# The recurrent branch of a two-layer block: second token tile mirrored, one stationary tile per head and level

**Profiler page.** One profiled execution on the slowest core, in us unless ns is written; L12 is line 12 of the kernel. 1 busy time (PEld: TensorE's weight loads), 2 busy tenths in 40 slices (PEclk: granted clock), 3 DMA queues, 4 the chain that ended last, 5 costly groups with the idle time before them and its releaser, 6 DMA issues.

```text
span 2819.5 us, 42108 instructions
## 1 busy us (share of the span) xinstructions
PE 2795.2 (99%) x16770; PEld 2458.0 (87%) x16770; DVE 1877.0 (67%) x2055; ACT 1258.6 (45%) x1185; POOL 63.6 (2%) x113
## 2 busy tenths in 40 slices
PE   8999999999999999999999999999999999999998
PEld 7888888888889988888888888888888888888997
DVE  8575655676565688877777455675555766766686
ACT  6454456633454445544444333443334345443542
POOL 0000000000000000000000000000000000000100
PEclk9999999999999999999999999999999999999999
DMA  7664434555446555554555555554554466556863
GB/s 264 229 220 158 158 141 158 176 177 177 172 178 240 209 210 192 185 187 183 189 181 192 213 195 190 203 187 180 190 182 168 169 212 201 194 191 224 286 221 135
DMA packets 95440, 544.22 MB, mean 193 GB/s; under 512 B 11325, under 2 KB 25790, under 8 KB 35296
## 3 DMA queue, kind: packets, MB, share of 16 engines
q1 hardware_dynamic: 86096, 511.01, 50.8%
q0 software_dynamic: 9232, 31.57, 3.1%
HBM read 523.57 MB, written 23.04 MB: 194 GB/s over the span
## 4 chain that ended last, share of the span: by engine, by line
PE 97%; DVE 1%; ACT 1%; DMA 1%; SPq 0%; issue 0%; DVEq 0%
PE gemm L534 48%; PE gemm L537 24%; PE mix L534 7%; PE mix L537 3%; PE gemm L529 2%; PE gemm L527 2%; PE gemm L528 2%; PE mix L529 1%; PE mix L527 1%; PE mix L528 1%; PE mix L813 1%; PE mix L632 1%; DMA raw<-wstream 1%; DVE wlo L1492 0%; PE mix L958 0%; PE mix L725 0%
## 5 line engine op out<-in xcount | busy, mean ns | idle before, releaser
L534 PE MATMUL gemm<-HX,whi 128*128 128x512 f32 x5504 | 1937.2, 399 | 1.9 <-DVE wlo L1492 0.7
L537 PE MATMUL gemm<-HX,wlo 128*128 128x256 f32 x5504 | 1486.9, 280 | 0.0
L1031 ACT ACTIVATE whi<-raw 128x2048 fp32r<-128x2048 f32 x467 | 893.3, 1914 | 1293.9 <-DMA raw<-wstream 1291.6
L1492 DVE TENSOR_TENSOR wlo<-raw,whi 128x2048 fp32r<-128x2048 f32 x466 | 1066.5, 2289 | 325.5 <-ACT whi L1031 324.5
L534 PEld LDWEIGHTS gemm<-HX,whi 128*128 128x128 f32 x5504 | 1017.7, 188 | 226.5 <-issue 4.7
L537 PEld LDWEIGHTS gemm<-HX,wlo 128*128 128x128 f32 x5504 | 1038.9, 189 | 28.8 <-issue 0.5
L1517 DVE TENSOR_REDUCE arena<-gemm 128x256 f32<-128x512 f32 (+1 forms) x169 | 116.5, 690 | 300.3 <-PE gemm L534 299.9
L534 PE MATMUL mix<-ACTX,whi 128*128 (+1 forms) x528 | 189.9, 399 | 0.0
L537 PE MATMUL mix<-ACTX,wlo 128*128 (+1 forms) x528 | 146.3, 281 | 0.0
L534 PE MATMUL mix<-UX,whi 128*128 128x512 f32 x352 | 124.3, 399 | 1.7 <-DVE wlo L1492 1.7
L534 PEld LDWEIGHTS mix<-ACTX,whi 128*128 128x128 f32 x528 | 98.5, 188 | 23.8
(11 more groups left out here) (376 smaller groups left out, 2396.3 us busy)
## 6 DMA issues: line engine op xcount, KB each, us to landing
raw<-wstream SPq DMA_DIRECT2D x467, 1024.0 KB, 4.8
scratch<-gate_scratch POOLq DMA_DIRECT2D x12, 512.0 KB, 5.6
gate_scratch<-scratch SPq DMA_DIRECT2D x32, 128.0 KB, 4.6
GL<-gate_scratch POOLq DMA_DIRECT2D x8, 512.0 KB, 5.3
gate_scratch<-arena SPq DMA_DIRECT2D x32, 128.0 KB, 4.6
bias_scratch<-row_scratch POOLq DMA_DIRECT2D x21, 192.0 KB, 5.3
raw<-wstream SPq DMA_DIRECT2D x12, 256.0 KB, 8.0
btile<-bias_scratch POOLq DMA_DIRECT2D x21, 128.0 KB, 2.4
```

The source lines that it names most:

```text
L534: return pe.matmul(bank.rearrange("p (c t) -> p c t", c=2), whi[slot][:, w], mx, start=first, stop=last)
L537: return pe.matmul(bank[:, 0:T], wlo[slot][:, w], mh, start=False, stop=False)
L1031: f(whi[slot][:, :], raw[slot][:, :], ACT.Copy).then_inc(s["hi_ready"], 1)
L1492: tt(wlo[slot][:, :], raw[slot][:, :], whi[slot][:, :].bitcast(F32), ALU.subtract).then_inc(s["lo_ready"], 1)
```

**Timings so far.**

| what | value |
|---|---|
| median of 3 runs | 2821.14 us |
| the profiled execution's own time, its span | 2821.26 us, 2819.5 us |
| busy: TensorE, VectorE, ScalarE | 2795.2, 1877.0, 1258.6 us (99%, 67%, 45% of the span) |
| chain that ended last | TensorE 97%, VectorE 1%, ScalarE 1%, DMA 1% |
| DMA over the span | 193 GB/s mean |
| granted TensorE clock | 0.998 of full speed |

**Task.**

```python
def hgrn2(q, f_pre, inp, g_out, lb, norm_gain):
    ...
    log_f = jnp.logaddexp(jnp.log(lb), jnp.log1p(-lb) + jax.nn.log_sigmoid(f_pre))
    k = (1.0 - lb) * jax.nn.sigmoid(-f_pre)
    ...
    def step(S, xs_c):
        qq, kk, vv, lf = xs_c
        b = jnp.cumsum(lf, axis=2)
        decay = jnp.exp(jnp.where(tri[:, :, None], b[:, :, :, None, :] - b[:, :, None, :, :], -jnp.inf))
        a = jnp.einsum('bhtd,bhsd,bhtsd->bhts', qq, kk, decay)
        o = jnp.einsum('bhts,bhse->bhte', a, vv) + jnp.einsum('bhtd,bhde->bhte', qq * jnp.exp(b), S)
        ...
    gate = jax.nn.sigmoid(g_out.astype(jnp.float32).reshape(B, T, H, HG_DV))
    return (rmsnorm(o, norm_gain) * gate).reshape(B, T, H * HG_DV)
```

**Patch.** The second token tile of each head is stored with its tokens in reverse order (queries, keys, forget factors, values), and turned back when the result is copied out. Seen in storage order, the first halves of one tile then lie where the second halves of the other lie. Thus one tile of 128 columns per head (KS) holds the keys of both token tiles, and another (QS) the queries of both; one matmul per head gives the scores of both token tiles, on both sides of the diagonal. At the end the two triangles are taken apart. The diagonal is no longer read off 16 matmuls: queries times keys are multiplied element by element on VectorE and summed over the partitions by 4 matmuls with a tile of ones, 512 columns wide.

```diff
 C_ID = C_EPS + 1
 C_NEGGE, C_NEG1, C_LE, C_SBM = (C_ID + i * P for i in range(1, 5))
 C_HGM = C_SBM + SEG
-C_ROW = C_HGM + 7 * P
+C_GT = C_HGM + 7 * P
+C_ROW = C_GT + P
 N_CONST = C_ROW + 1
...
         def tiles(a, b):
             return A[:, a:b, :].rearrange("p a t -> p (a t)")
+        def heads_of(view, t):
+            v = view.rearrange("p (h t) -> p h t", t=T)
+            return v[:, :, T - 1:P - 1:-1] if t else v[:, :, 0:P]
+        def by_head(view):
+            return view.rearrange("p (h t) -> p h t", t=P)
+        HALF = HEADS * P
+        HK, HQ, HF = tiles(28, 36), tiles(12, 20), tiles(36, 44)
+        KS, QS = tiles(52, 56), tiles(56, 60)
+        AA0, AA1 = tiles(8, 12), SCR[:, 2048:3072]
+        def pattern(view, start, *dims):
+            return bass.AP(view.tensor, view.offset + start, [view.ap[0]] + [list(d) for d in dims])
+        def firsts(view, m):
+            return pattern(view, 0, (HALF + m, 2), (2 * m, HALF // (2 * m)), (1, m))
+        def seconds(view, m):
+            return pattern(view, m, (HALF - m, 2), (2 * m, HALF // (2 * m)), (1, m))
+        def seams(m):
+            return pattern(HF, m - 1, (HALF + 1, 2), (2 * m, HALF // (2 * m)), (0, m))
+        def ks(m):
+            return pattern(KS, 0, (m, 2), (2 * m, HALF // (2 * m)), (1, m))
+        def qs(m):
+            return pattern(QS, m, (-m, 2), (2 * m, HALF // (2 * m)), (1, m))
         Y_ORDER = (0, 3, 2, 1)
...
             ins.then_inc(s["hgv_t"], 1)
             advance(1)
             pe.wait_ge(s["hgv_done"], 1)
-            pe.wait_ge(s["hg_k"], 1)
-            for i in range(2 * HEADS):
-                h, t = i // 2, slice((i % 2) * P, (i % 2) * P + P)
-                ins = pe.matmul(M[:, i // 4, (i % 4) * P:(i % 4) * P + P], A[:, 28 + h, t], A[:, 44 + h, t], start=True, stop=True)
-            ins.then_inc(s["hg_s"], 1)
             for lv in range(8):
-                advance(HG_STEP + 1 if lv == 0 else HG_STEP)
+                if lv == 0:
+                    advance(HG_STEP - 1)
+                    pe.wait_ge(s["hg_kq"], 1)
+                    for b in range(4):
+                        ins = pe.matmul(M[:, 2 + b, :], ones, SCR[:, b * 512:(b + 1) * 512], start=True, stop=True)
+                    ins.then_inc(s["hg_d"], 1)
+                    advance(2)
+                else:
+                    advance(HG_STEP)
                 pe.wait_ge(s["hg_x2"], lv + 1)
-                if lv < 7:
-                    pe.wait_ge(s["hg_a"], lv + 1)
-                    for i in range(2 * HEADS):
-                        x = A[:, 36 + i // 2, (i % 2) * P:(i % 2) * P + P]
-                        ins = pe.matmul(M[:, i // 4, (i % 4) * P:(i % 4) * P + P], x, x, start=True, stop=True)
-                    ins.then_inc(s["hg_s"], 1)
-                else:
-                    for h in range(HEADS):
-                        ins = pe.matmul(M[:, 4 + h // 4, (h % 4) * P:(h % 4) * P + P], A[:, 36 + h, 0:P], A[:, 36 + h, P:T],
-                                        start=True, stop=True)
-                    ins.then_inc(s["hg_c"], 1)
+                if lv:
+                    pe.wait_ge(s["hg_a"], lv)
+                for h in range(HEADS):
+                    w = slice(h * P, h * P + P)
+                    ins = pe.matmul(M[:, (4 if lv == 7 else 0) + h // 4, (h % 4) * P:(h % 4) * P + P], KS[:, w], QS[:, w],
+                                    start=True, stop=True)
+                ins.then_inc(s["hg_c"] if lv == 7 else s["hg_s"], 1)
             advance(1)
             pe.wait_ge(s["hg_a"], 8)
             pe.wait_ge(s["hg_cc"], 1)
             cross = tiles(16, 20)
             for h in range(HEADS):
-                o = M[:, h // 2, (h % 2) * T:(h % 2) * T + T]
-                pe.matmul(o[:, 0:P], A[:, 60 + h, 0:P], A[:, 8 + h, 0:P], start=True, stop=True)
-                pe.matmul(o[:, P:T], A[:, 60 + h, 0:P], cross[:, h * P:h * P + P], start=True, stop=False)
-                ins = pe.matmul(o[:, P:T], A[:, 60 + h, P:T], A[:, 8 + h, P:T], start=False, stop=True)
+                o, w = M[:, h // 2, (h % 2) * T:(h % 2) * T + T], slice(h * P, h * P + P)
+                pe.matmul(o[:, 0:P], A[:, 60 + h, 0:P], AA0[:, w], start=True, stop=True)
+                pe.matmul(o[:, P:T], A[:, 60 + h, 0:P], cross[:, w], start=True, stop=False)
+                ins = pe.matmul(o[:, P:T], A[:, 60 + h, P:T], AA1[:, w], start=False, stop=True)
             ins.then_inc(s["hg_o"], 1)
             advance(3)
             pe.wait_ge(s["head_sq"], 3)
...
             act.wait_ge(s["evac_done"], use(B_G))
             act.wait_ge(s["sb_out"], HEADS)
-            f(tiles(28, 36), tiles(52, 60), ACT.Sigmoid, scale=-1.0).then_inc(s["hg_k"], 1)
+            for t in range(2):
+                f(by_head(HK[:, t * HALF:(t + 1) * HALF]), heads_of(tiles(52, 60), t), ACT.Sigmoid, scale=-1.0)
+            for t in range(2):
+                ins = f(by_head(HQ[:, t * HALF:(t + 1) * HALF]), heads_of(tiles(44, 52), t), ACT.Copy)
+            ins.then_inc(s["hg_k"], 1)
             advance(1)
             act.wait_ge(s["hgv_t"], 1)
             f(tiles(60, 68), M[:, 0:4, :].rearrange("p a b -> p (a b)"), ACT.Copy).then_inc(s["hgv_done"], 1)
...
             def decays(lv):
                 m = 1 << lv
-                X = tiles(36, 44).rearrange("p (b two m) -> p b two m", two=2, m=m)
-                F = tiles(52, 60).rearrange("p (b two m) -> p b two m", two=2, m=m)
                 act.wait_ge(s["hg_x0"], lv + 1)
-                f(X[:, :, 1, :], F[:, :, 1, :], ACT.Exp)
-                f(X[:, :, 0, :], X[:, :, 0, :], ACT.Exp).then_inc(s["hg_x1"], 1)
+                if lv == 7:
+                    f(QS, HF[:, HALF:2 * HALF], ACT.Exp)
+                else:
+                    f(qs(m), seconds(HF, m), ACT.Exp)
+                f(KS, KS, ACT.Exp).then_inc(s["hg_x1"], 1)
             decays(0)
             advance(HG_STEP)
...
             f(tiles(16, 20), M[:, 4:6, :].rearrange("p a b -> p (a b)"), ACT.Copy).then_inc(s["hg_cc"], 1)
             advance(1)
             act.wait_ge(s["hg_o"], 1)
-            me.mark(f(tiles(44, 52), M[:, 0:4, :].rearrange("p a b -> p (a b)"), ACT.Copy))
+            for t in range(2):
+                o = M[:, 0:4, :].rearrange("p a b -> p (a b)").rearrange("p (h t) -> p h t", t=T)
+                ins = f(heads_of(tiles(44, 52), t), o[:, :, t * P:t * P + P], ACT.Copy)
+            me.mark(ins)
             advance(1)
             me.hold()
             f(tiles(36, 44), tiles(44, 52), ACT.Square).then_inc(s["head_sq"], 1)
...
                     join(tile(i + dst0), gps[(u0 + j) % 2][:, :]).then_inc(s["evac_done"], 1)
                 return take
+            def to_arena_turned(dst0):
+                def take(n, u0, i, j):
+                    dve.wait_ge(s["gemm_done"], n + 1)
+                    d, pair = tile(i + dst0), halves(gps[(u0 + j) % 2][:, :])
+                    dve.tensor_reduce(d[:, 0:P], pair[:, 0:P, :], AX, ALU.add)
+                    dve.tensor_reduce(d[:, T - 1:P - 1:-1], pair[:, P:T, :], AX, ALU.add).then_inc(s["evac_done"], 1)
+                return take
             def to_gates(n, u0, i, j):
                 dve.wait_ge(s["gemm_done"], n + 1)
                 join(gates[0:56, :], gps[(u0 + j) % 2][0:56, :]).then_inc(s["evac_done"], 1)
...
             stages = ((0, N_NSA - 1, to_arena), (N_NSA - 1, B_SB, lambda i: to_gates),
                       (B_SB, B_CW, lambda i: to_arena(20 + i)), (B_CW, B_CW + 2, lambda i: None),
                       (B_CW + 2, B_CW + 3, lambda i: to_arena(20 + N_SB1)), (B_CW + 3, B_CW + N_CW + 1, lambda i: None),
-                      (B_CW + N_CW + 1, B_G, lambda i: to_arena(20 + N_SB1 + 1 + i)), (B_G, B_G0, lambda i: to_ring(0, i)),
+                      (B_CW + N_CW + 1, B_HG + 16, lambda i: to_arena(20 + N_SB1 + 1 + i)),
+                      (B_HG + 16, B_HG + 24, lambda i: to_arena_turned(60 + i)), (B_HG + 24, B_G, lambda i: to_arena(68 + i)), (B_G, B_G0, lambda i: to_ring(0, i)),
                       (B_G0, B_Y, to_scratch),
                       (B_B, B_Z, to_arena), (B_Z, B_G2, lambda i: to_arena(58 + i)), (B_G2, B_Y2, lambda i: to_ring(1, i)))
...
             advance(B_G + 2 - at[0])
             dve.wait_ge(s["hg_ln"], 1)
-            me.link(stt(tiles(52, 60), tiles(52, 60), 0.0, SCR[:, 0:2048], ALU.min, ALU.subtract))
+            for t in range(2):
+                ins = stt(by_head(HF[:, t * HALF:(t + 1) * HALF]), heads_of(tiles(52, 60), t), 0.0, heads_of(SCR[:, 0:2048], t),
+                          ALU.min, ALU.subtract)
+            me.link(ins)
             def to_seam(lv):
                 m = 1 << lv
-                X, F = (tiles(a, a + 8).rearrange("p (b two m) -> p b two m", two=2, m=m) for a in (36, 52))
-                end = F[:, :, 0, m - 1:m].to_broadcast([P, 1024 // m, m])
-                tt(X[:, :, 0, :], end, F[:, :, 0, :], ALU.subtract).then_inc(s["hg_x0"], 1)
+                if lv == 7:
```

(51 more changed lines are left out.)

**After the run.** The edit hardly moved the run time (-0.33%).

The changed kernel takes 2811.22 us (median of 7 runs, 2810.08 to 2811.86), the kernel before in the same comparison 2821.09 us (7 runs, 2818.78 to 2823.21). That is 9.9 us less, a ratio of 0.9967 with an interval of 0.9957 to 0.9977. The profiled execution of after has a span of 2809.4 us, that of before 2819.5 us, a difference of 10.1 us.

The account below looks back on a forecast made before the run. TensorE was taken to bound the kernel where the change acts. Removing 72 matmuls (16.8 us) and adding four wide ones (3.6 us) gives 13.2 us less; 2808.2 us was forecast, range 2806.0 to 2812.0 us.

Parts of the forecast that it names:

- the main mechanism: Between levels: TensorE is busy 25.00 of 25.00 us, so time taken from its own instructions comes off the end.
- The sum of the prediction: Whole kernel: 72 float32 matmuls removed, worth 16.8 us, minus 3.6 us for four ones matmuls, 13.2 us less.
- fraction of a microsecond of waiting: Start of the branch: the element-wise product, about 2.3 us, and ScalarE's extra copies may cost this much waiting, once.
- the diagonal's 16 matmuls: Diagonal: these were counted among the 72 removed float32 matmuls, at 0.233 us each, as time won on TensorE.
- the unit price of a matmul: Line 813: 112 matmuls take 26.1 us, so each removed float32 matmul of 128x128 was priced at 0.233 us.
- VectorE did not become the limit: Levels: the predicated copy shrinks from 2.59 to about 1.3 us, other operations stay 1.22 us; 18 us of work fits.
- The way to the other side: Levels: new access patterns at half speed, VectorE needs more than a level's 24 us, TensorE waits; 2828 us.

**Why the prediction was nearly right, and where it failed.**

**The direction and the main mechanism held.** The prediction took TensorE as the bound and counted the matmuls that go. The main cause of the gain is that each of seven levels has 8 float32 matmuls in place of 16. With the level part of the change alone, and the diagonal read off 16 matmuls as before, the kernel took 2807.69 us against 2820.37 us, 12.7 us less. The traces give the same: a group of 16 takes 3.73 us and one of 8 takes 1.95 us (15.6 us for eight groups), and 7 x (3.73 - 1.95) = 12.5 us. From the first matmul of the levels to the first matmul with the values it took 189.2 us before and 176.7 us after, also 12.5 us less.

**The size was 3.3 us too large.** The sum of the prediction was 13.2 us, 9.9 us came. From the 2821.14 us it started from, the sum gives 2807.9 us; 2808.2 us was forecast, and the 0.3 us between them have no term but the "fraction of a microsecond of waiting". The forecast stands against 2811.22 us, inside its range of 2806.0 to 2812.0 us. Two steps were off.

**The step that failed: the diagonal's 16 matmuls were counted as time won.** The prediction put all 72 removed matmuls on the path, 16.8 us, 3.7 us of it for the diagonal, since TensorE shows no idle time in the levels. But 16 of them stood ahead of a place where TensorE has to wait for VectorE. There VectorE has a queue of about 6 us (the subtraction that completes the forget factors' logarithm, the first subtraction of the levels, the diagonal), which itself waits for ScalarE's logarithm, and only behind it comes the sum of a weight block's two halves, which frees the accumulator bank that TensorE needs next. That sum began at 545.80 us before and at 545.86 us after, whatever TensorE had done. Before, the 3.73 us of diagonal matmuls filled the time and 0.2 us of waiting was left at that sum; after, the wait is 3.65 us. The four wide matmuls that replace them come three blocks later, where nothing is waited for, and cost their full 3.6 us. A sign of it was in the trace before: the only waits of TensorE between 500 and 800 us, 0.6 us in all, are for this sum and the next one, in the blocks behind the diagonal's matmuls. With the diagonal's part of the change alone the kernel took 2825.01 us, 4.6 us slower than the kernel before, where the prediction's terms give 0.1 us faster (3.7 - 3.6). With 16 unread matmuls put back into the gap, on top of the whole change, it took 2810.59 us, no more than without them; with the same 16 at a level it took 2816.69 us, and there the levels were 3.6 us longer than in the whole change (180.3 against 176.7 us).

**"A fraction of a microsecond of waiting, once" was 3.0 us more, for another reason than named.** The prediction looked for new work on VectorE and ScalarE. The product is no new work: it takes the 2.28 us of the read that it replaces. ScalarE's extra copies take about 2 us at 522.7 us and move what follows by only 0.1 us (VectorE's queue begins at 540.12 in place of 540.02 us). That the queue on VectorE has no slack is shown by doubling the product: the wait grew from 3.6 to 6.0 us. When the queue begins is set by ScalarE, which was busy 19.9 of the 20 us up to 540 us and whose logarithm VectorE waited for; that is read from the trace, and no run varied it.

The Trainium skill, Perfetto Trace Analysis, section Optimizing Scalar/DVE Operations, says of engines that are not saturated but cause bubbles elsewhere that breaking up instructions may let work complete sooner. This trace bears out a part of it: VectorE is busy only 67% of the span, and TensorE waits for it. But in the stretch itself, between 540 and 560 us, VectorE is busy 17.7 of 20 us. No run here broke up or reordered that queue, so what it would give is not shown.

**The smaller step: the unit price of a matmul.** 26.1 us / 112 = 0.233 us was used for every removed matmul. A group's busy time has a tail that doesn't shrink with it: 3.73 us for 16 and 1.95 us for 8 make 1.78 us for 8 more, 0.2225 us each. For 56 matmuls of the levels that is 12.5 us and not 13.0 us.

**The account.** The levels took 12.5 us less. The stretch ahead of them, from the small matmuls at 524.3 us to the first level, took 2.5 us more (42.6 against 40.1 us), because of the wait. That is 10.0 us less, and the spans of the two profiled executions differ by 10.1 us. The engine's own sum agrees: TensorE's busy time fell by 12.2 us, of which 12.5 from the levels and 0.1 from the diagonal (3.73 - 3.6) would make 12.6; the other 0.4 us are not attributed. TensorE's idle time in the span rose from 24.3 us (2819.5 - 2795.2) to 26.4 us (2809.4 - 2783.0), which is 3.0 us more at the sum and 0.9 us less elsewhere, 0.4 of that in the wait at the start (8.3 and 7.9 us). 12.2 - 2.1 = 10.1 us, the difference of the spans.

**What held besides.** VectorE did not become the limit in the levels: the predicated copy fell to 1368 ns (1.3 us had been estimated), an operation on 1024 elements in the new patterns took 1221 ns as before, and 18.0 of 25 us were busy. The way to the other side, patterns at half the speed and 2828 us, did not come, and that time had no working. An estimate from the rows after: the five VectorE operations of a level (four of 1.22 us and the copy of 1.37 us) taking twice as long would add 6.2 us to the 18.0 us of 25, 24.2 us in all, so even then VectorE would only have come near the limit.

**What to carry to other kernels.**

A busy share of 100% in the stretches that one looked at is no warrant for the stretch beside them: before an instruction of the bounding engine is counted as won, look for the next wait on that engine behind it, and for what ends that wait. If what ends it doesn't move, the instruction was filler, its removal gains nothing, and a replacement outside the gap costs its full time. Here the replacement could not simply move into the gap: the product that it reads is ready only at 545.94 us, when the gap is nearly over. The best of the kernels measured is the one that keeps the 16 matmuls of the diagonal and changes only the levels, 2807.69 us.

A change with several parts should be priced part by part: here one part gave 12.7 us and the other took 4.6 us back when alone. The two do not add up to the 9.9 us of the whole to the microsecond; in the profiles, 1.4 us of that is the fallen clock of the next section, which the diagonal alone had and the whole change had not.

**What the runs showed of the hardware.**

The wait has a second cost that comes and goes. Until it began, TensorE had been at work without a break for over 20 us at full clock, 2.4 GHz. In three of the four profiles with a wait of 3.46 us or more, the granted clock fell to half of that, 1.2 GHz, before the wait was over. The matmul pairs behind it then took longer: with the diagonal alone a pair took 0.64 us at first (546.95 to 547.59 us), in place of 0.35 us.

From the end of the wait to the start of the four wide matmuls it took 5.63 us in the whole change (546.69 to 552.32, wait 3.65 us, clock 1.00 throughout), 7.04 us with the diagonal alone (546.17 to 553.21, wait 3.46 us), 7.11 us with the product twice (548.31 to 555.42, wait 6.01 us) and 8.38 us with the unread matmuls at a level (545.20 to 553.58, wait 3.58 us). So a wait of about the same length, 3.46 to 3.65 us, cost nothing more in one profile and 1.4 and 2.75 us in two others. The Trainium skill, TensorE: Matmul & The Clock Gate, section What's actually happening, says that the throttled state is the default and that activity releases it; the traces agree, with 0.50 granted behind the idle stretch and 1.00 again a few microseconds of work later.

Inside the profiled executions these sizes add up: with the unread matmuls at a level, the stretch ahead of the levels is 2.7 us longer than in the whole change (45.3 against 42.6 us), and with the product twice it is 3.8 us longer (46.4 us), 2.4 of wait and 1.5 of clock. Whether the fallen clock is also what the medians took beyond the expected times (2825.01 for 2824, 2814.27 for 2813.5, 2816.69 for 2814.9 us) is not shown, since the clock of that stretch is known only for the profiled executions.
